# An expert phase whose first transposes, row sums and half a projection stand at other places

## The diff under test

1. `unit_gu` takes a list of sides. At the start of an item TensorE waits for `silu_done`, forms side 0 of the second unit, transposes h of the first unit, and then forms side 1. Ahead of the first item ScalarE no longer waits for both sides, and VectorE waits for them itself.
2. `add_rows` is split. The gates by rank (`rank_gates`) stand on VectorE ahead of the last item's loop of units; the scaling goes to ScalarE (`acc_scaled`) ahead of the last item's last pass of that loop; VectorE's multiply-add stands there too, in place of behind the last unit.
3. `pT(2)` stands ahead of the last two granules' split instead of behind them, and the first half of the projection ahead of the last unit's down products.

```diff
...
             sem("y_seen"))
+        rank_ready, acc_scaled = sem("rank_ready"), sem("acc_scaled")
         dve_step, pool_step = sem("dve_step"), sem("pool_step")
...
-            def proj_half(layer, g, kk, turns=0):
+            def proj_half(layer, g, kk, turns=0, counts=(1, 1)):
                 pe.wait_ge(lo_done, turns * 2 * RING + (2 * g + kk + 1))
...
                                          w_hi[:, g % RING, w], w_lo[:, g % RING, w], kk == 0, kk == 1)
-                m.then_inc(used, 1)
+                if counts[kk]:
+                    m.then_inc(used, counts[kk])
...
-            def unit_gu(g, turns, tokens=None):
-
-                for side in range(2):
+            def unit_gu(g, turns, tokens=None, sides=(0, 1)):
+
+                for side in sides:
                     for h in range(2):
...
             def item(i, last):
+                pe.wait_ge(silu_done, i * EU + (FB + 1))
+                unit_gu(G_MOE + 4, i * EU, None, (0,))
                 unit_turn(i * EU + (FB + 1))
...
                     turn_src()
-                unit_gu(G_MOE + 4, i * EU)
+                unit_gu(G_MOE + 4, i * EU, None, (1,))
                 pe.wait_ge(y_evac, i + 1)
...
                 if last:
+                    pe.wait_ge(pT_ready, 2)
+                    proj_half(1, G_MOE, 0, i * EU + EU, (0, 2))
                     pe.wait_ge(selT_ready, 1)
...
                           skip_group_check=True).then_inc(sc_done, 1)
-            pe.wait_ge(pT_ready, 2)
-            for kk in range(2):
-                proj_half(1, G_MOE, kk, last_item * EU + EU)
+            proj_half(1, G_MOE, 1, last_item * EU + EU, (0, 2))
             turn_x(4, 0, True)
...
                     unit_silu()
+                    if last and end is None:
+                        pT(2)
                     if end:
...
                     unit(u, False)
-                unit(EU - 2, not last)
                 if last:
-                    pT(2)
-                else:
+                    act.wait_ge(rank_ready, 1)
+                    act.wait_ge(y_loaded, 32)
+                    for t in range(T):
+                        act.activation(acc[:, t, :], acc[:, t, :], ACT.Copy, scale=by_rank[:, 0, t:t + 1]).then_inc(acc_scaled, 1)
+                unit(EU - 2, None if last else True)
+                if not last:
                     for q in (4, 5, 6):
...
             hi(G_MOE + 6)
-            product(G_MOE + 4)
             act.wait_ge(table_ready, 1)
...
-            def add_rows():
+            def rank_gates():
...
                 step(dve.tensor_reduce(by_rank[:, 0, :], part_gate.rearrange(tE, t=T), AXX, ALU.add))
-                dve.wait_ge(y_loaded, 32)
+                dve.sem_inc(rank_ready, 1)
+
+            def add_rows():
+
                 for t in range(T):
-                    step(dve.tensor_scalar(acc[:, t, :], acc[:, t, :], by_rank[:, 0, t:t + 1], None, ALU.mult))
+                    dve.wait_ge(acc_scaled, t + 1)
                     dve.scalar_tensor_tensor(out=acc[:, t, :], in0=xn[:, t, :], scalar=by_rank[:, 1, t:t + 1],
...
                     unit_hidden(i * EU + u + (FB + 2))
+                    if last and end is None:
+                        pT(2)
                     if end:
...
+                if last:
+                    rank_gates()
                 with dve.Fori(0, EU - 2) as u:
                     unit(u, False)
-                unit(EU - 2, not last)
                 if last:
-                    pT(2)
                     add_rows()
-                else:
+                unit(EU - 2, None if last else True)
+                if not last:
                     for q in (4, 5, 6):
...
             lo(G_MOE + 6)
+            dve.wait_ge(used, 2 * (G_MOE + 4))
             with dve.Fori(0, last_item) as i:
...
```

## The program it belongs to

```python
def moe_swiglu(h, w_router, b_router, w_gu, w_down):
    logits = (h @ w_router) + b_router
    top_logit, top_idx = lax.top_k(logits, TOP_K)          # 2 of 8
    top_w = jax.nn.softmax(top_logit, axis=-1)
    gates = jnp.sum(one_hot(top_idx, N_EXPERTS) * top_w[..., None], axis=-2)
    for e in range(N_EXPERTS):
        out = out + gates[..., e:e + 1] * swiglu(h, w_gu[e], w_down[e])

# in the layer: swiglu(h) = (silu(gate) * up) @ w_down, gate and up = h @ w_gu, E_FF = 3584
x = x + rms_norm(ffn, norm_g[layer, 3])
gate = jax.nn.sigmoid(x @ ple_w_gate[layer])
x = x + gate * (p[layer] @ ple_w_proj[layer])
```

## Where the time went without the edit

| | before |
| --- | --- |
| median of three runs | 1519.24 us (1518.81 to 1524.04) |
| profiled execution, time | 1523.19 us |
| profiled execution, span | 1521.4 us |
| busy: TensorE, VectorE, ScalarE | 1482.4, 1248.0, 1001.9 us |
| granted clock over the span | 0.99 |
| read from HBM | 444 MB, 297 GB/s |

### One profiled run, no edit

How to read it: one execution, slowest core, us unless ns; L and a number is a source line. 1 busy time by engine, 2 the same in 40 slices (tenths; PEclk the granted TensorE clock), 3 DMA queues, 4 the chain that set the end, 5 groups by cost and what they waited for, 6 DMA issues and landing times.

```text
span 1521.4 us, 23764 instructions
## 1 busy us (share of the span) xinstructions
PE 1482.4 (97%) x6931; PEld 1231.4 (81%) x6931; DVE 1248.0 (82%) x1591; ACT 1001.9 (66%) x1267; POOL 36.3 (2%) x43
## 2 busy tenths in 40 slices
PE   8999999999988899999999999999999999999988
PEld 6877888788887688888888888888888888888876
DVE  6996545584867899988998899899989989898995
ACT  6555444375233577777877777787777778778762
POOL 1000000000000000000000000000000000000000
PEclk9999999999989999999999999999999999999999
DMA  7666655555331899999999999999999999999960
GB/s 271 214 216 220 198 189 178 177 167 184 111 111 42 281 402 386 349 376 410 336 378 410 363 349 409 381 334 411 390 324 409 405 336 386 401 348 381 410 240 28
DMA packets 124743, 453.09 MB, mean 298 GB/s; under 512 B 13968, under 2 KB 13968, under 8 KB 124704
## 3 DMA queue, kind: packets, MB, share of 16 engines
q1 hardware_dynamic: 119952, 435.25, 76.6%
q0 software_dynamic: 4752, 17.34, 3.2%
HBM read 444.14 MB, written 8.39 MB: 297 GB/s over the span
## 4 chain that ended last, share of the span: by engine, by line
PE 91%; DVE 6%; ACT 1%; issue 1%; DMA 0%; DVEq 0%; SPq 0%; ACTq 0%
PE PS L447 28%; PE PS L449 28%; PE PS L448 28%; DVE w_lo L1279 2%; PE PS L835 2%; PE PS L689 2%; DMA raw<-in_w_in_ab 0%; ACT w_hi L940 0%; DVE xT_lo L1349 0%; PE PS L497 0%; PE PS L801 0%; PE PS L515 0%; ACT xT_hi L955 0%; PE PS L583 0%; DVE x L1337 0%
## 5 line engine op out<-in xcount | busy, mean ns | idle before, releaser
L1279 DVE TENSOR_TENSOR w_lo<-raw,w_hi 128x1024 fp32r<-128x1024 f32 x486 | 568.7, 1220 | 33.2 <-ACT w_hi L940 31.0
L447 PE MATMUL PS<-w_hi,xT_hi 128*128 128x512 f32 x1424 | 566.5, 398 | 8.9 <-DVE w_lo L1279 4.0
L449 PE MATMUL PS<-w_lo,xT_hi 128*128 128x512 f32 x1424 | 557.9, 392 | 0.0
L448 PE MATMUL PS<-w_hi,xT_lo 128*128 128x512 f32 x1424 | 556.9, 391 | 0.0
L940 ACT ACTIVATE w_hi<-raw 128x1024 fp32r<-128x1024 f32 x486 | 489.6, 1061 | 71.5 <-PE PS L449 44.5
L1279 DVE TENSOR_TENSOR w_lo<-SC,w_hi 128x1024 fp32r<-128x1024 f32 x340 | 392.0, 1219 | 10.6 <-ACT w_hi L940 9.0
L940 ACT ACTIVATE w_hi<-SC 128x1024 fp32r<-128x1024 f32 x340 | 337.1, 1060 | 13.9 <-PE PS L449 9.8
L447 PEld LDWEIGHTS PS<-w_hi,xT_hi 128*128 128x128 f32 x1424 | 269.8, 189 | 63.8 <-issue 6.6
L449 PEld LDWEIGHTS PS<-w_lo,xT_hi 128*128 128x128 f32 x1424 | 268.9, 189 | 58.0
L448 PEld LDWEIGHTS PS<-w_hi,xT_lo 128*128 128x128 f32 x1424 | 269.4, 189 | 53.9
L447 PE MATMUL PS<-w_hi,hT_hi 128*128 128x512 f32 x536 | 208.9, 390 | 4.2 <-DVE hT_lo L1488 4.2
(11 more groups left out here) (261 smaller groups left out, 651.3 us busy)
## 6 DMA issues: line engine op xcount, KB each, us to landing
raw<-in_e_w_gu SPq DMA_DIRECT2D x226, 512.0 KB, 7.4
SC<-in_e_w_gu SPq DMA_DIRECT2D x222, 512.0 KB, 7.5
SC<-in_e_w_down SPq DMA_DIRECT2D x114, 512.0 KB, 7.3
raw<-in_e_w_down SPq DMA_DIRECT2D x110, 512.0 KB, 7.2
raw<-in_ffn_w_gu SPq DMA_DIRECT2D x44, 512.0 KB, 5.0
raw<-in_w_in_c SPq DMA_DIRECT2D x32, 512.0 KB, 5.6
raw<-in_ffn_w_down SPq DMA_DIRECT2D x22, 512.0 KB, 4.8
raw<-in_w_in_ab SPq DMA_DIRECT2D x20, 512.0 KB, 7.2
```

The lines of the kernel that those rows point to most:

```text
L447: pe.matmul(out, a_hi, b_hi, start=start, stop=False, skip_group_check=True)
L448: pe.matmul(out, a_lo, b_hi, start=False, stop=False, skip_group_check=True)
L449: return pe.matmul(out, a_hi, b_lo, start=False, stop=stop, skip_group_check=True)
L1279: dve.tensor_tensor(w_lo[:, g % RING, part], raw_part(g, s), w_hi[:, g % RING, part].bitcast(F32), ALU.subtract).then_inc(lo_done, 1)
```

## A guess before measuring

TensorE, busy 942.4 of 944 us in the expert phase, was taken as the bound. Waits less the gain at item 1 (15.4) plus slow clock (8.2) less tail (1.1) gave +22.5 on 1519.2: 1542 us, range 1530 to 1550 us.

## On the chip

Slower: a run takes 1.3% more time than it did.

The changed kernel takes **1540.89 us** (median of 4 runs, 1539.64 to 1542.34) against 1520.85 us for the kernel before (4 runs): ratio 1.0131, 95% interval 1.0112 to 1.015, so 20.0 us or 1.3% slower. The profiled execution has a span of 1538.7 us in 1540.48 us.

The account below looks back on a forecast made before the run.

Parts of the forecast that it names:

- item 1: First item's start: TensorE goes on without its 3.02 us wait, second transposes at 547.3 in place of 548.88: 1.6 us won.
- wait at the second transposes, items 2 to 7: TensorE waits 2.3 us for VectorE's late h ahead of the second unit's transposes in each item.
- the same, item 8: Wait at the last item's second transposes: 2.3 us plus 0.9 us for the gates by rank on VectorE, 3.2 us.
- slow clock, items 1 to 7: TensorE at about half clock after each 2.3 us wait: 0.93 us charged for each of seven, 6.5 us.
- slow clock, item 8: TensorE at about half clock after the last item's 3.2 us wait: the full 1.7 us charged.
- tail with its clock: After the last item: gate products start 2.8 us earlier, less 1.7 us for slow clock there: 1.1 us won.
- The mechanism: Item starts: hT 5.0 us later, ten subtractions queued behind it on VectorE, next h's 2.7 us margin exceeded, TensorE waits 2.3 us.
- (a): All eight waits at second transposes are followed by the slow clock: 5.4 us more, 1547 us; chance 0.22.
- (b): None of the seven shorter waits at second transposes is followed by the slow clock: 6.5 us less, 1535 us; chance 0.22.
- (c): Weights come late too: third unit of each item waits 1.5 us for loads, 12 us more, 1554 us; chance 0.08.
- (d): Later hT is absorbed within the next h's 2.7 us margin, no item waits: 1512.5 us; chance 0.12.

Follow-up runs that it names:

- the order alone: Kernel before with only the transposes of each item's first unit moved behind 24 products of the next unit; row sums, pT and half projections unmoved: 1540.72 us, ratio 1.0131.
- 36 products: Changed kernel with 36 products of the next unit ahead of the first transposes in place of 24: 1573.79 us (one run).
- the tail's edits alone: Changed kernel with TensorE's order at the start of an item as in the kernel before; row sums and half projection stay moved: 1520.41 us, ratio 0.9995.
- 12 products: Changed kernel with 12 products of the next unit ahead of the first transposes in place of 24: 1517.12 us, ratio 0.9973.
- ScalarE's order: Changed kernel with the copies of granules 8 and 9 ahead of hT on ScalarE only, VectorE's program left as it is: 1539.75 us (one run).

## Looking back

### Why the prediction came out as it did

The sum by steps, forecast and trace (us; positive is slower):

| step | forecast | trace |
| --- | --- | --- |
| item 1 | -1.6 | -2.6 |
| wait at the second transposes, items 2 to 7 | 6 x 2.3 = 13.8 | 6 x 2.34 = 14.0 |
| the same, item 8 | 3.2 | 3.8 |
| slower start behind a wait | not charged | 7 x 0.278 = 1.9 |
| slow clock, items 1 to 7 | 6.5 | 2.9 |
| slow clock, item 8 (trace: with its slower start) | 1.7 | 2.7 |
| tail with its clock | -1.1 | -3.4 |
| sum | +22.5 | +19.3 |

The spans differ by 17.3 us (1538.7 - 1521.4), as 2.0 us more went between the two executions ahead of item 1, where the change does nothing; the medians differ by 20.0 us.

**The mechanism** held, and in size: hT late, ten subtractions behind it, a wait of 2.34 us where 2.3 was forecast, VectorE idle 7.83 us where 7.8 was. The runs show its parts one by one: the order alone costs everything, moving ScalarE's copies alone leaves the wait, and the wait is what the shift of hT has beyond the margin of 2.7 us.

**The price of the clock** was the worst term. "A wait of 2.3 us lies 0.55 of the way, so I charge 0.93 us for each of the seven" treated the clock as a matter of a wait's length. In the trace two of the seven were followed by a slow stretch: from item 2's second transposes to item 3's is 790.64 - 666.70 = 123.94 us, 1.49 us over the ordinary 122.45 us, and item 5 has 1.38 us. In all 2.9 us, 0.41 us per wait; a fall itself cost less than the 1.7 us charged. The Trainium skill ("TensorE: Matmul & The Clock Gate", section "HAM oscillation — how this bites in real kernels") tells of a kernel that waits some 3 to 5 us in each pass and restarts each pass at the slow clock. The run with 36 products agrees, at waits of 5.0 to 6.2 us (8 of 8). The prediction and its rival (a) carried this over to shorter waits, of 2.3 us, and so came to 13.6 us; at 2.34 us the trace has 2 of 7.

**What was not charged.** Behind a wait the transposes take 0.74 us where they took 0.47 us, in the chain of waits: their first part no longer overlaps the product ahead of them (0.16 us), and the rest takes 0.11 us longer (0.74 in place of 0.63 us in the timeline). An ordinary item is 122.45 - 2.34 - 119.83 = 0.28 us longer than its wait explains (119.83 us is (1267.88 - 548.88) / 6). That small term in every item made up half of what the clock was overcharged.

**Item 8** waits 3.80 us, not 3.2, and both parts of the sum were too small. The gates by rank cost 1.2 us at this place (3.80 against 2.60 us with the order alone), where the five operations were summed to 0.9 us: VectorE stands another 0.34 us behind the last of them.

```profile
1397.89 4.63 DVE L1287 TENSOR_TENSOR w_lo<-SC,w_hi 128x1024 fp32r<-128x1024 f32 x4 [0.34 <-DVE seg L1785]
```

And without the gates item 8 waits 2.60 us, not 2.34, as TensorE comes 0.26 us earlier there: in the last item two small products stand behind the transposes where the others have four. The kernel before shows it, with 17.03 us between these transposes in item 8 and the 17.29 us of item 7 that the sum used. A longer stretch at half clock follows, 19.50 us in place of 16.84 us from these transposes to the next.

**Item 1** won 2.6 us where 1.6 was forecast, as reading the number of items cost TensorE nothing; the value taken was the upper bound. Of the 2.6 us, 1.6 us are the slow stretch at 532 us: with the tail's edits alone, in the profile without that stretch, the head takes 33.4 us in place of 35.0 us.

**The tail** won 3.4 us in the trace, not 1.1: TensorE reached the gate 0.6 us earlier than worked out, and the gate ran at full clock, where 1.7 us were charged. The charge was sound as a risk: three of the other profiles show it (28.9 to 29.1 us from the gate to the end, with 12 products, with ScalarE's order and in the second one of the tail alone). The forecast erred in another way: the slow stretch which the profiled execution of before had in its tail was taken for a part of every execution. The run with the order alone, with the same tail, has none.

**Rivals.** (a), all eight slow, fell: three of eight. (b), none of the seven slow: two of seven, so the truth lies between forecast and (b). (c), late loads, didn't come: from 526 to 1492 us no wait of ScalarE for a load is longer than 0.30 us, and TensorE waits for no weights there. (d), absorbed, is not what the change does, but the place at which it decides is right: with the ten subtractions cut to six behind hT, or hT 2.3 us late instead of 5.0, the waits of items 2 to 7 are gone. Its 1512.5 us compares with 1514.5 and 1517.1 us in those two.

The time lies 1.1 us from the forecast and well inside the range, but that it came so near is luck: terms were too high by 6.9 us (clock, tail, item 1) and too low by 3.7 us (slower start, item 8, 0.2 us of the waits), which leaves 3.2 us in the trace and 2.5 us in the medians; and the kernel before came out at 1520.85 us in place of the 1519.24 us that the sum was added to.

### What to carry to other kernels

An operation that is moved on one engine moves the waits of engines that weren't touched: ask what stands behind the waiting instruction in its own program, and compare the sum of that with the margin of its result. When a consumer is delayed, bring the work that doesn't depend on it ahead of its wait; here four subtractions and their copies at another place turned 20 us lost into 7 us won, head and tail included. And price a slow clock by the share of cases in which a row of the trace shows it, not by how long the wait is; a profiled execution that has one is not the median.

### What the hardware showed that was not expected

Waits of the same length are not treated alike. 2.34 us were followed by half clock in two of seven items of the changed kernel, and in the same two, 2 and 5, of the run with the order alone; waits of 2.06 us in three of seven (items 1, 3 and 6, with ScalarE's order). At the old place of the first transposes, waits of 3.02 to 3.05 us were followed by it in four of five profiles; in the tail, the pair of 0.9 and 1.53 us in three of eight. The waits of 2.60 to 3.80 us in item 8 were followed by it in all three profiles, a wait of 2.88 us in the tail wasn't. So the length of a wait does not settle it between 1.5 and 3 us; what else does was not tried.
